# A decoder layer with 32 experts: expert rows scattered plainly to four rows per token and summed late, down weights in 8 KB runs

## The edit

- Each of a token's four experts writes its row, without adding, to a row of its own in `y_rows` (2,048 rows of 4 KB). The list of rows carries token x 4 + place for that; the router's small product has six parts to an entry in place of five.
- The last two experts write to `late_rows` (one row per token), the last one with an add.
- Both arrays are filled with zeros by SyncE after the projections of the mixer; the second state of the delta rule waits for it, as the source is the zero state.
- `total_rows` and `y_rows` are loaded once the last expert's gate and up weights are used and all but the last two experts' rows are written: 1 MB (two of the four rows of 128 tokens) at a time into two buffers, added by VectorE into `SUM`. Then `late_rows` is loaded, added, and the end goes on as before on `SUM`.
- A tile of `w_down` holds rows 2p and 2p + 1 on partition p, 8 KB in one run, in place of two rows of 4 KB that lie 128 rows apart. The transposes of the activations take every second column to match.

```diff
         t[:, tt, :, 0] = tok[:, None]
-        t[:, tt, :, 1] = tok[:, None]
+        t[:, tt, :, 1] = tok[:, None] * TOPK + np.arange(TOPK)
...
+        y_rows = nc.dram_tensor("y_rows", (SEQ * TOPK, D), F32, kind="Internal").ap()
+        late_rows = nc.dram_tensor("late_rows", (SEQ, D), F32, kind="Internal").ap()
...
+        SUM = W[:, 8 * TW:10 * TW].rearrange("p (t n) -> p t n", t=NT)
+        y_pair = [W[:, (10 + j) * TW:(11 + j) * TW].rearrange("p (k n) -> p k n", k=2) for j in range(2)]
...
-        dn_d = w_down[0].rearrange("e (q j p) n -> e q p j n", p=P, j=2)
+        dn_d = w_down[0].rearrange("e (q p j) n -> e q p j n", p=P, j=2)
...
+            sp.wait_ge(pool_wrote, 1)
+            for rows, a in ((y_rows, SEQ * TOPK // P), (late_rows, SEQ // P)):
+                sp.dma_start(rows.rearrange("(p a) (b n) -> p (a b) n", p=P, n=SEQ),
+                             ST[0].unsqueeze(1).to_broadcast([P, 2 * a, SEQ])).then_inc(st_table, 16)
...
             sp.wait_ge(w_used, extra_at(n_extra - 1) + KD)
             sp.dma_start(X1C, x1_cols).then_inc(ld_ple, 16)
             sp.dma_start(PG[1], w_pg_k[:, :, 512:1024]).then_inc(ld_ple, 16)
+            sp.wait_ge(st_total, 16 * NT)
+            for t in range(NT):
+                sp.dma_start(SUM[:, t, :], total_rows[t * P:(t + 1) * P, :]).then_inc(ld_total[t], 16)
+            sp.wait_ge(y_sent, (NE - 2) * 16)
+            for n in range(2 * NT):
+                t, pair = divmod(n, 2)
+                if n >= 2:
+                    sp.wait_ge(rows_added, n - 1)
+                rows = y_rows[t * P * TOPK:(t + 1) * P * TOPK, :].rearrange("(p k) n -> p k n", k=TOPK)
+                sp.dma_start(y_pair[n % 2], rows[:, 2 * pair:2 * pair + 2, :]).then_inc(ld_w[n % 2], 16)
             sp.wait_ge(y_sent, (n_extra + NE) * 16)
+            sp.wait_ge(rows_added, 2 * NT)
             for t in range(NT):
-                sp.dma_start(X1[:, t, :], total_rows[t * P:(t + 1) * P, :]).then_inc(ld_total[t], 16)
+                sp.dma_start(X1[:, t, :], late_rows[t * P:(t + 1) * P, :]).then_inc(ld_total[t], 16)
...
-                sp.dma_start(out[t * P:(t + 1) * P, :], X1[:, t, :]).then_inc(st_out, 16)
+                sp.dma_start(out[t * P:(t + 1) * P, :], SUM[:, t, :]).then_inc(st_out, 16)
...
+            def row_columns(k):
+                return slice(k * P, (k + 1) * P)
+
+            def act_columns(k):
+                return slice(k // 2 * 2 * P + k % 2, (k // 2 + 1) * 2 * P, 2)
...
-                transpose_rows(g_t, at_mm)
+                transpose_rows(g_t, at_mm, columns=act_columns)
...
-                last = mm(bank[1][:, 5 * NE:10 * NE], where[:, n, :], who[:, n, :],
+                last = mm(bank[1][:, 5 * NE:11 * NE], where[:, n, :], who[:, n, :],
...
+                if c == 1:
+                    dve.wait_ge(st_table, 48)
...
+            link(V.scalar_tensor_tensor(word[0], word[0], float(TOPK), found[:, 2, :], ALU.mult, ALU.add))
...
+            for n in range(2 * NT):
+                t = n // 2
+                dve.wait_ge(ld_total[t], 16)
+                dve.wait_ge(ld_w[n % 2], 32 + n // 2 * 16 + 16)
+                row, y = SUM[:, t, :], y_pair[n % 2]
+                if n % 2:
+                    dve.wait_ge(rows_added, n)
+                link(V.tensor_tensor(row, row, y[:, 0, :], ALU.add))
+                V.tensor_tensor(row, row, y[:, 1, :], ALU.add).then_inc(rows_added, 1)
+
             for t in range(NT):
-                dve.wait_ge(ld_total[t], 16)
+                dve.wait_ge(ld_total[t], 32)
+                dve.wait_ge(rows_added, 2 * t + 2)
+                row = SUM[:, t, :]
+                link(V.tensor_tensor(row, row, X1[:, t, :], ALU.add))
...
-                G.indirect_dma_start(total_rows, bass.IndirectOffsetOnAxis(to.bitcast(U32), 0),
+                G.indirect_dma_start(y_rows, bass.IndirectOffsetOnAxis(to.bitcast(U32), 0),
                                      y_few if few else y_t, None,
-                                     bounds_check=SEQ - 1, oob_is_err=False, compute_op=ALU.add
-                                     ).then_inc(y_sent, 16)
+                                     bounds_check=SEQ * TOPK - 1, oob_is_err=False).then_inc(y_sent, 16)
+
+            def send_late(i, few=False, add=True):
+
+                pool.wait_ge(y_evac, i + 2)
+                step()
+                to = d_few[0:FEW, 0:1] if few else d_idx[:, 0:1]
+                G.indirect_dma_start(late_rows, bass.IndirectOffsetOnAxis(to.bitcast(U32), 0),
+                                     y_few if few else y_t, None, bounds_check=SEQ - 1, oob_is_err=False,
+                                     **(dict(compute_op=ALU.add) if add else {})).then_inc(y_sent, 16)
...
-            take_slots(slots[0:FEW, NE - 2, 1:3], few=True)
+            take_slots(slots[0:FEW, NE - 2, 0:3:2], few=True)
             send(NE - 3)
             pool.wait_ge(y_sent, (NE - 2) * 16)
-            take_slots(slots[:, NE - 1, 1:3])
-            send(NE - 2, few=True)
+            take_slots(slots[:, NE - 1, 0:3:2])
+            send_late(NE - 2, few=True, add=False)
             pool.wait_ge(y_sent, (NE - 1) * 16)
-            send(NE - 1)
+            send_late(NE - 1)
```

More of the change, by code:

```diff
@@ L56 @@
 C_TOKEN = C_COUNT + P
-C_TOTAL = C_TOKEN + 32
+C_TOTAL = C_TOKEN + 48
 def constants():
@@ L83, in constants @@
     c[:, C_COUNT:C_COUNT + P] = np.arange(P)
-    c[:, C_TOKEN:C_TOKEN + 32:2] = np.arange(NT * TOPK) // TOPK + 1
-    c[:, C_TOKEN + 1:C_TOKEN + 32:2] = r[:, None]
+    c[:, C_TOKEN:C_TOKEN + 48:3] = np.arange(NT * TOPK) // TOPK + 1
+    c[:, C_TOKEN + 1:C_TOKEN + 48:3] = r[:, None]
+    c[:, C_TOKEN + 2:C_TOKEN + 48:3] = np.arange(NT * TOPK) % TOPK
     c[:, C_FIRST:C_FIRST + NE] = np.where(np.arange(NE) % 2 == 0, FEW, P)
@@ L187, in hybrid_layer @@
         LN = PT[:, :, :].rearrange("p a n -> p (a n)").rearrange("p (k n) -> p k n", k=2)
-        LN2 = W[:, 8 * TW:9 * TW].rearrange("p (k n) -> p k n", k=2)
+        LN2 = W[:, 0:TW].rearrange("p (k n) -> p k n", k=2)
+        SUM = W[:, 8 * TW:10 * TW].rearrange("p (t n) -> p t n", t=NT)
+        y_pair = [W[:, (10 + j) * TW:(11 + j) * TW].rearrange("p (k n) -> p k n", k=2) for j in range(2)]
         C = sb("C", [P, C_TOTAL])
@@ L247, in hybrid_layer @@
         y_few = QK[0:FEW, 2:4, :].rearrange("p a n -> p (a n)")
-        parts_of = C[:, C_LEVEL + 384:C_LEVEL + 424].bitcast(BF16).rearrange("p (n v) -> p n v", v=5)
+        parts_of = C[:, C_LEVEL + 640:C_LEVEL + 688].bitcast(BF16).rearrange("p (n v) -> p n v", v=6)
         left = C[:, C_LEVEL + 424:C_LEVEL + 440]
@@ L252, in hybrid_layer @@
         word = [C[:, C_LEVEL + 504 + 32 * j:C_LEVEL + 536 + 32 * j] for j in range(2)]
-        who = PT[:, 0:3, :].rearrange("p a n -> p (a n)").bitcast(BF16)[:, 0:16 * 5 * NE].rearrange(
+        who = PT[:, 0:3, :].rearrange("p a n -> p (a n)").bitcast(BF16)[:, 0:16 * 6 * NE].rearrange(
             "p (n w) -> p n w", n=NT * TOPK)
@@ L280, in hybrid_layer @@
         st_total = sem("st_total")
+        rows_added = sem("rows_added")
         (split_done, x_hi, x_lo, wi_hi, wi_lo, proj_done, evac_done, conv_done, ba_split, ba_mm, ba_rows, ba_done, silu_done,
@@ L303, in hybrid_layer @@
          act_ready, at_mm, ah_ready, al_ready, y_evac, y_sent, dg_ready, gi_ready,
-         gu_low_out, gu_lifted, dn_low_out, dn_lifted, order_ready, pe_steps, fin_rstd, fin_scaled, fin_done, pool_steps) = (sem(n) for n in (
+         gu_low_out, gu_lifted, dn_low_out, dn_lifted, order_ready, steps, fin_rstd, fin_scaled, fin_done) = (sem(n) for n in (
             "gathered gathered_few xgt_mm xh_ready xl_ready hi_ready lo_ready hi_used w_used h_read sig_ready "
             "act_ready at_mm ah_ready al_ready y_evac y_sent dg_ready gi_ready "
-            "gu_low_out gu_lifted dn_low_out dn_lifted order_ready pe_steps fin_rstd fin_scaled fin_done pool_steps").split())
+            "gu_low_out gu_lifted dn_low_out dn_lifted order_ready steps fin_rstd fin_scaled fin_done").split())
         block = ctx.enter_context(nc.Block())
@@ L484, in _ @@
                     load_down(e, extra_at(j - 1) + KD)
+                sp.wait_ge(w_used, extra_at(n_extra))
+                sp.sem_inc(steps, 1)
             sp.wait_ge(w_used, extra_at(n_extra - 1) + KD)
@@ L895, in _, with transpose_rows @@
             last.then_inc(gT_mm, 1)
-            def transpose_rows(src, done, first_bank=6):
+            def row_columns(k):
+                return slice(k * P, (k + 1) * P)
+            def act_columns(k):
+                return slice(k // 2 * 2 * P + k % 2, (k // 2 + 1) * 2 * P, 2)
+            def transpose_rows(src, done, columns=row_columns):
                 for q in range(2):
@@ L899, in transpose_rows, with transpose_few @@
                         k = 4 * q + j
-                        last = tr(bank[first_bank + q][:, j * P:(j + 1) * P], src[:, k * P:(k + 1) * P], ident)
```

(55 more changed lines are left out.)

## The program it belongs to

```python
x = layer_norm(DEEPNORM_ALPHA * x + mix, ln1_g[i], ln1_b[i])
ffn = moe(x, w_router[i], b_router[i], w_gate_up[i], b_gate_up[i], w_down[i], b_down[i])
ple = sigmoid(x @ w_ple_gate[i] + b_ple_gate[i]) * (p[i] @ w_ple_proj[i])
x = layer_norm(DEEPNORM_ALPHA * x + ffn + ple, ln2_g[i], ln2_b[i])

def expert_block(args):
    xblk, e = args
    hgu = jnp.dot(xblk, w_gate_up[e]) + b_gate_up[e]
    gate = jnp.minimum(hgu[:, :D_EXPERT], SWIGLU_LIMIT)
    up = jnp.clip(hgu[:, D_EXPERT:], -SWIGLU_LIMIT, SWIGLU_LIMIT)
    act = (up + 1.0) * (gate * jax.nn.sigmoid(SWIGLU_ALPHA * gate))
    return jnp.dot(act, w_down[e]) + b_down[e]
...
y = jax.ops.segment_sum(yb * buf_gate[:, None], buf_tok, num_segments=t + 1)[:t]
```

## Baseline

| | |
|---|---|
| time, median of 3 runs (lowest to highest) | 1628.91 us (1626.58 to 1632.64) |
| profiled execution, its own time | 1632.25 us |
| its span in the profile | 1630.4 us |
| TensorE products, busy | 1514.5 us, 93% |
| VectorE, busy | 1307.2 us, 80% |
| ScalarE, busy | 1055.8 us, 65% |
| moved by DMA | 466.41 MB, mean 286 GB/s |

### Profiler output for the unedited kernel

One profiled execution on the slowest core, in us unless ns is written; L12 is line 12 of the kernel. 1 busy time (PEld: TensorE's weight loads), 2 busy tenths in 40 slices (PEclk: granted clock), 3 DMA queues, 4 the chain that ended last, 5 costly groups with the idle time before them and its releaser, 6 DMA issues.

```text
span 1630.4 us, 20539 instructions
## 1 busy us (share of the span) xinstructions
PE 1514.5 (93%) x6772; PEld 1118.4 (69%) x6772; DVE 1307.2 (80%) x1060; ACT 1055.8 (65%) x879; POOL 596.7 (37%) x161
## 2 busy tenths in 40 slices
PE   7989987989898899999989999999899999999987
PEld 6766666964354677777768777677677776777763
DVE  6186655624286899999999998999999999899954
ACT  4154454231114698798887887888778887798743
POOL 0000211000001027866740674467442685157603
PEclk9999998999888899999999999999999999999999
DMA  8230005002239799999999999999999999999943
GB/s 285 83 104 0 1 1 207 0 1 69 90 141 391 291 400 410 402 402 401 405 387 384 407 392 384 393 406 389 373 408 391 401 397 375 396 393 389 409 153 129
DMA packets 98331, 466.41 MB, mean 286 GB/s; under 512 B 13122, under 2 KB 13634, under 8 KB 65092
## 3 DMA queue, kind: packets, MB, share of 16 engines
q1 hardware_dynamic: 91124, 449.10, 69.4%
q0 software_dynamic: 7168, 16.79, 4.2%
HBM read 452.87 MB, written 21.63 MB: 291 GB/s over the span
## 4 chain that ended last, share of the span: by engine, by line
PE 57%; DVE 17%; DMA 13%; issue 8%; ACT 5%; DVEq 0%; SPq 0%; ACTq 0%
DMA W<-in_w_down_dram 13%; PE PS L924 11%; DVE WR L1912 11%; PE PS L976 5%; PE PS L929 5%; PE PS L1000 4%; PE PS L832 3%; PE PS L524 3%; PE PS L807 3%; PE PS L522 3%; PE PS L984 2%; PE PS L569 1%; PE PS L685 1%; ACT QKR L1347 1%; PE PS L696 1%
## 5 line engine op out<-in xcount | busy, mean ns | idle before, releaser
L1912 DVE TENSOR_TENSOR WR<-W,w_hi 128x2048 fp32r<-128x2048 f32 x383 | 854.4, 2280 | 31.9 <-ACT w_hi L1381 31.4
L1381 ACT ACTIVATE w_hi<-W 128x2048 fp32r<-128x2048 f32 x383 | 721.9, 1915 | 128.8 <-PE PS L924 52.6
L2101 POOL COPY g_idx<-slots 128x1 int32 (+1 forms) x16 | 108.5, 6784 | 144.5 <-DMA total_rows<-QK,d_few 79.1
L944 PE MATMUL PS<-WR,xh 128*128 128x512 f32 x512 | 147.4, 410 | 9.0 <-DVE WR L1912 4.1
L2116 POOL DMA_INDIRECT total_rows<-ET,d_idx x16 | 121.1, 7566 | 88.6 <-ACT ET L1364 87.2
L2101 POOL COPY g_few<-slots 64x1 int32 (+1 forms) x16 | 51.3, 3208 | 268.3 <-DMA total_rows<-ET,d_idx 100.0
L939 PE MATMUL PS<-w_hi,xh 128*128 128x512 f32 x512 | 143.1, 402 | 2.5 <-ACT w_hi L1381 2.5
L924 PE MATMUL PS<-w_hi,xh 128*128 128x512 f32 x512 | 139.8, 395 | 0.0
L924 PE MATMUL PS<-w_hi,xl 128*128 128x512 f32 x512 | 137.8, 391 | 0.0
L929 PE MATMUL PS<-WR,xh 128*128 128x512 f32 x512 | 137.4, 390 | 0.0
L944 PEld LDWEIGHTS PS<-WR,xh 128*128 128x128 f32 x512 | 90.7, 189 | 56.8 <-DVE WR L1912 41.0
(11 more groups left out here) (372 smaller groups left out, 2445.8 us busy)
## 6 DMA issues: line engine op xcount, KB each, us to landing
W<-in_w_gate_up_dram SPq DMA_DIRECT2D x256, 1024.0 KB, 19.7
W<-in_w_down_dram SPq DMA_DIRECT2D x128, 1024.0 KB, 20.9
W<-in_w_in_dram SPq DMA_DIRECT2D x6, 2048.0 KB, 9.4
W<-in_w_out_dram SPq DMA_DIRECT2D x1, 4096.0 KB, 13.9
W<-in_w_ple_gate_dram SPq DMA_DIRECT2D x2, 2048.0 KB
XA<-in_xT_dram SPq DMA_DIRECT2D x4, 512.0 KB, 6.9
W<-in_w_in_dram SPq DMA_DIRECT2D x4, 512.0 KB, 7.5
QK<-in_x_dram SPq DMA_DIRECT2D x1, 2048.0 KB, 7.7
```

The lines of the kernel that those rows point to most:

```text
L944: last = mm(bank[n], xh[:, k, :], gu_lo[k][:, n * 512:(n + 1) * 512], start=False, stop=(k == KD - 1))
L1381: A(w_hi[k % HI_SLOTS][:, :], raws[k], ACT.Copy).then_inc(hi_ready, 1)
L1912: V.tensor_tensor(lows[k], raws[k], w_hi[k % HI_SLOTS][:, :].bitcast(F32), ALU.subtract).then_inc(lo_ready, 1)
L2101: G.tensor_copy(idx, tokens).then_inc(gi_ready, 1)
```

## Measured

About level: a run takes 0.35% less time than it did.

The changed kernel took 1623.99 us (median of 20 runs, 1615.69 to 1629.47) against 1629.59 us before (20 runs, 1621.33 to 1635.55): a ratio of 0.9965, 95% interval 0.9951 to 0.9978. It is faster, by 5.6 us, a third of the 16 us forecast, and within half a per cent of the kernel before.

A forecast was written before the change was run, and what follows sets the result against it. The prediction took the DMA to bound the expert stage, with VectorE close behind. From 1628.9 us it took 22 for the stage and added 6 for the end: 1613 us, 8 chances in 10 between 1590 and 1632.

The forecast's parts named there:

- What bounds the stage: Expert stage: the DMA sets the pace, VectorE about 4% idle, so cheaper DMA gains at most 40 us.
- The rival: Expert stage: VectorE already paces it, only 5 us come back, the end costs 15, for 1639 us; slower had chance 0.14.
- What the accumulate costs: Expert stage's scatter: adding costs about 26 us of a full queue, 68 us against 42 at the hardware queue's rate.
- The 8 KB runs: Expert stage's down weights: 8 KB runs instead of 4 KB may add a little gain, given no size.
- The stage's term: Expert stage: 22 us saved, from about 26 for the accumulate with some lost where VectorE, TensorE or the row chain hands over.
- The end: After the expert stage: loads and adds of the sum bring the first gate tile 6 to 8 us later; charged 6 us.
- TensorE's third gate product: At the end: TensorE's third gate tile waits for the delayed first gate tile; within the 6 us charged.
- The zeros: Attention stage: 10.5 MB of zeros, about 26 us of transfers on idle queues, off the path.

## Looking back

### Why the prediction was wrong: the stage gained more, and the end gave most of it back

The cause of the small result: the cheaper transfers took some 30 us out of the expert stage (33.5 between the two traces), and the new sum at the end put 24 to 25 us back in. With the sum alone left out the kernel took 1599.0 us, 25.0 less than the changed kernel's 1624.0. With the transfers alone put back as they were, accumulate and 4 KB runs both, it took 1654.5 us: 30.5 more than the changed kernel, and 24.7 more than the 1629.8 that the kernel before took beside it. By these medians 30.5 us went and 25.0 came back, which is 5.5 of the 5.6 us measured.

**What bounds the stage: right.** The prediction took the DMA for the limit, with VectorE 4% behind, worth at most 40 us. (It read the DMA share as full in both of its short stretches; in one of them it is 0.93.) The stage gained 33.5 us and ended with VectorE full: its busy time between 900 and 1,100 us rose from 192.2 to 199.6 of 200 us. Its idle time ahead of the low-part passes, when it waits for ScalarE's high part and through it for weights, fell from 31.9 us in the whole run to 8.1. The rival, that VectorE paced the stage before and only 5 us would come back, is refuted by the same numbers. TensorE filled at the same time: its products rose from 192.9 to 198.8 of the 200 us, and the chain of waits of that stretch, 33.2% of which had been loads of down weights, now lies in TensorE's products and VectorE's passes. Which of the two holds the stage next, no run separates.

**What the accumulate costs: close, and in part by luck.** From the time that the software queue's packets took beyond the hardware queue's rate, 26 us were estimated, and 22 taken. With the accumulate alone put back, over rows of zeros, the stage lengthened by 23.9 us and the run by 25.8; with 4 KB runs in place, putting it back lengthened the run by 23.3 (1631.2 to 1654.5). So little or nothing of the 26 was lost. But the plain scatter did not come down to the hardware queue's rate, 42 us, as the estimate had it, but to 47. By the shares on the pages, putting the accumulate back cost the software queue 21 us, and the hardware queue about 6 for its own unchanged bytes (1,176 to 1,182); only together do they come near the 26. The Trainium skill, "DMA: Bandwidth & Descriptors", section "Rules for kernel authors", says that an accumulating DMA reads its destination and writes it later. The traces agree as to time and show nothing of the read: the same 16.79 MB took 68 us with the accumulate, before as well as with it alone put back, and 47 without, while the bytes read from device memory are 463.36 MB in the changed kernel with or without it.

**The 8 KB runs: left out of the sum.** The prediction called them a little that no row prices. With 4 KB runs alone put back the stage was 7.6 us longer and the run 7.2; with the accumulate in place as well, the step from 4 KB to 8 KB was 1047.7 - 1038.6 = 9.1 us. The stage's term was mis-sized mostly by that part: 33.5 us in the trace, 30.5 by the medians, and not 22.

**The end: the step that failed.** It was charged 6 us, and costs 24 to 25. The prediction expected the first tile 6 to 8 us later than before. It starts 58.2 us after the last activation pass, where it started 34.0 after it: 24.2 us later. The 58.2 us are, by the chain of waits:

- 10.9 us (1521.6 to 1532.5) until the first load of expert rows is issued. The buffers for the sum lie in the ring of weight tiles, so nothing can be loaded before the last experts' tiles are used, at 1525 us. SyncE then issues 6 MB first: the gate's inputs and weights, and the totals.
- 14.8 us until the first 1 MB has landed behind those 6 MB. VectorE has nothing else to do from 1533.7 us on and sits idle for 13.7.
- 29.3 us (1547.3 to 1576.6) for the eight pieces through two buffers. Their adds are 16 passes of 1.23 us, 19.7 us. Every second piece is waited for again (3.2, 2.6 and 2.4 us), because its load is issued only when a buffer is free and takes 5 to 6 us.
- 3.2 us for the late rows, which wait for the last add although the last late row had landed by about 1552.4 us, 24 us earlier.

So no part of the sum is done while the last expert runs: its first add, at 1547.4 us, comes behind the expert's last product, which ends at 1544.2. The time from the first tile to the end did not change (37.5 and 37.3 us), but its pace-setter did. Before, TensorE's gate products came every 9.83 us. Now three of the four are done before the first tile starts, and still the second tile follows the first after 7.0 us and the others after 9.1 and 9.0, because each goes round between VectorE and ScalarE. The timeline of the changed kernel's ScalarE and VectorE, from one tile to the next (start, duration, engine, line):

```profile
1584.86 1.24 ACT L1492 ACTIVATE W<-W,small 128x1024 f32<-128x1024 f32 x1 [0.49 <-DVE small L2085]
1586.12 1.28 ACT L1337 ACT_TABLE_LOAD   x1
1587.41 0.60 ACT L1337 ACTIVATE ET<-PS 128x512 f32<-128x512 f32 x1
1588.03 1.28 ACT L1299 ACT_TABLE_LOAD   x1
...
1588.10 0.69 DVE L1918 TENSOR_TENSOR ET<-ET,PS 128x512 f32<-128x512 f32 x1 [2.13 <-ACT ET L1337]
1588.82 2.75 DVE L2062 TENSOR_TENSOR W<-W,ET 128x512 f32<-128x512 f32 x1
```

The next tile's sigmoid (L1337) stands behind this tile's square root (L1299) and scaling (L1492) in ScalarE's order, with an ACT_TABLE_LOAD of 1.28 us on either side. The 2 us by which the later rounds are longer are the add of 2.75 us, which took 0.69 us for the first tile. The prediction also had TensorE's third gate product wait for the first tile, which missed: that product ran on time, at 1563.7 us, and it was the third projection product and the fourth gate product that waited, for 10.8 and 2.0 us. As TensorE is no longer the limit there, that moves nothing.

**The rest.** The zeros cost nothing that the traces show: the first low part starts between 503.1 and 512.2 us in the five traces with the zero fill, and at 510.7 without. That spread, in a stretch that none of the edits touches, also says how far single traces can be subtracted: 3.8 of the 13.3 us between the two profiles lie there. The other 9.5 are stage and end, -33.5 + 24.0. The medians lie only 5.6 us apart, and two single executions can well differ by that much more: the 20 runs of the kernel before lie between 1621.3 and 1635.6 us.

### What to carry to other kernels

In a stage whose chain of waits runs in good part through the loads (33% of it here, before the change), the packet time on the page can serve as a price list: the surplus of one queue over the other's rate gave the accumulate at 26 us, and it cost 23 to 26. A DMA share of 1.0 alone is not enough for that, as it stayed at 1.01 when VectorE and TensorE had filled. Work moved from a scatter to the end has to be priced there as a chain, from the first moment at which its buffers are free, with what stands ahead of it in the queue, and not as bytes or adds. Read also what limits the stage next, as the room up to there caps every saving.

### What the runs showed of the hardware that was not expected

- Transposes of 64 rows that read every second column are slower. Instructions of one line on TensorE, with packed columns (the kernel with 4 KB runs) and then with every second one (the changed kernel), minimum, median and maximum ns:

```profile
L935 PE MATMUL PS<-C,ET x96: 221/223/272, 731.7 to 1442.3; 64*128 64x64 f32 x96
```

```profile
L935 PE MATMUL PS<-C,ET x96: 277/282/328, 728.0 to 1431.3; 64*128 64x64 f32 x96
```

  The 7 to 9 us that the 8 KB runs gained are what is left after this cost; it was not measured by itself.
- VectorE's add of 128x512 in the end took 0.69 us for the first tile and 2.75, 2.67 and 2.67 us for the next three, where an add of GpSimd on the tile before (2.34 us, from 1588.7 us for the second tile) overlaps it. VectorE's add ended 0.55 to 0.56 us after GpSimd's each time (1591.57 and 1591.01 us for the second tile). In the kernel before and in the one with the sum left out it was 0.53 to 0.54 us, in three tiles each, though the add took anything from 0.98 to 2.74 us there. So it reads as waiting for GpSimd's add to end. VectorE's add ahead of it, one of whose inputs is TensorE's result (PS), stayed at 0.69 us beside GpSimd's multiply.
- The plain scatter of 128 rows has records of 20.5 us on GpSimd in the changed kernel, and landed 27.9 us (median) after its issue. With 4 KB runs it was 3.9 us on average and 10.7 us, while there GpSimd's copies of the row list for 128 rows took 15.1 us on average in place of 2.7. What fills these records was not tried; with 199.6 of 200 us of VectorE busy, VectorE did not wait for it.
